# Split attention waits, a router taken from unscaled rows, 16-bit slot comparisons and later waits for row stores in a two-block transformer kernel

## The diff under test

In the attention, bias and row max are taken for even and odd heads separately, each with its own count, and exponentials and turns follow half by half. For tiles with two key blocks the product with the values is now made with the values as the stationary side (64 columns) and 128 moving columns, two heads into the two halves of the partitions; its result is copied, turned back by four transposes, and copied again. Tiles with one key block have their result copied by VectorE instead of ScalarE.
Beside the last projection TensorE turns the unscaled rows `x2` instead of `hrow`. The norm's gain is multiplied into the router's weights once, the products of the eight channel chunks go into four partition quarters and are added by a small product (`pick`), the row's scale and the shift's part are applied in the router block by two VectorE operations. The side steps go up to NT + 2 instead of NT + 4. GpSimd's waits for the row stores stand ahead of the first gather. The slot numbers and the table that they are compared with are bf16, with the token tile as innermost dimension; GpSimd makes that table.

```diff
@@ -1568,15 +1569,16 @@
                 nkey = [2 if (j * P) % length and length > P else 1 for j in range(NT)]
                 ngrp = [2 * n for n in nkey]
                 gsum = [sum(ngrp[:j]) for j in range(NT + 1)]
-                counts = {"sc": NT, "sb": NT, "exp": NT, "tr": gsum[NT], "pt0": gsum[NT] // 2, "pt1": gsum[NT] // 2,
-                          "pv": NT, "og": NT, "nm": NT, "bias": 32}
+                done = [sum(nkey[:j]) for j in range(NT + 1)]
+                counts = {"sc": NT, "sb": 2 * NT, "exp": 2 * NT, "tr": gsum[NT], "pt0": done[NT], "pt1": done[NT],
+                          "pv": done[NT], "og": done[NT], "nm": 2 * NT, "bias": 32}
                 counts.update({f"out{x}": 16 * len(range(x, NT, 3)) for x in range(3)})
...
@@ -1586,37 +1588,37 @@
                                        kk[rows, h // 2, k0:k0 + w], start=True, stop=True)
                     mm.then_inc(sn["sc"], 1)
-                def soft(dve, link, j):
+                def biased(dve, j, par):
                     w = 2 * P - nkey[j] * P
-                    if j == 0:
-                        dve.wait_ge(sn["bias"], bs["bias"] + 32)
-                    dve.wait_ge(sn["sc"], bs["sc"] + j + 1)
-                    if j >= 2:
-                        dve.wait_ge(sn["tr"], bs["tr"] + gsum[j - 1])
-                    for par in range(2):
-                        ins = dve.scalar_tensor_tensor(
-                            sbuf[:, j % 2, par, :, w:], ps[:, 2 * par:2 * par + 2, :].rearrange(
-                                "p a (b k) -> p (a b) k", b=2)[:, :, w:], 0.125,
-                            bias[:, par, :, w:], ALU.mult, ALU.add)
-                        if par == 0:
-                            link(ins)
-                        else:
-                            ins.then_inc(sn["sb"], 1)
-                    dve.wait_ge(sn["sb"], bs["sb"] + j + 1)
-                    if j >= 3 or g:
+                    if par == 0:
+                        if j == 0:
+                            dve.wait_ge(sn["bias"], bs["bias"] + 32)
+                        dve.wait_ge(sn["sc"], bs["sc"] + j + 1)
+                        if j >= 2:
+                            dve.wait_ge(sn["tr"], bs["tr"] + gsum[j - 1])
+                    dve.scalar_tensor_tensor(
+                        sbuf[:, j % 2, par, :, w:], ps[:, 2 * par:2 * par + 2, :].rearrange(
+                            "p a (b k) -> p (a b) k", b=2)[:, :, w:], 0.125,
+                        bias[:, par, :, w:], ALU.mult, ALU.add).then_inc(sn["sb"], 1)
+
+                def row_max(dve, j, par):
+                    w = 2 * P - nkey[j] * P
+                    if par == 0 and (j >= 3 or g):
                         dve.wait_ge(sn[f"out{j % 3}"], bs[f"out{j % 3}"] + 16 * (j // 3))
-                    dve.tensor_reduce(og[:, j % 3, 520:528].rearrange("p (hh two) -> p two hh", two=2),
-                                      sbuf[:, j % 2, :, :, w:], X, ALU.max, negate=True
+                    dve.wait_ge(sn["sb"], bs["sb"] + 2 * j + par + 1)
+                    dve.tensor_reduce(og[:, j % 3, 520 + par:528:2], sbuf[:, j % 2, par, :, w:], X, ALU.max, negate=True
                                       ).then_inc(sn["nm"], 1)
                 def exponentials(act, j):
                     w0 = 2 * P - nkey[j] * P
-                    act.wait_ge(sn["nm"], bs["nm"] + j + 1)
-                    for h in range(HEADS):
-                        part = sbuf[:, j % 2, h % 2, h // 2, w0:]
-                        e = act.activation(part, part, ACT.Exp, bias=og[:, j % 3, 520 + h:521 + h],
-                                           accum_out=og[:, j % 3, 512 + h:513 + h])
-                    e.then_inc(sn["exp"], 1)
+                    for par in range(2):
+                        act.wait_ge(sn["nm"], bs["nm"] + 2 * j + par + 1)
+                        for hh in range(4):
+                            h = 2 * hh + par
+                            part = sbuf[:, j % 2, par, hh, w0:]
+                            e = act.activation(part, part, ACT.Exp, bias=og[:, j % 3, 520 + h:521 + h],
+                                               accum_out=og[:, j % 3, 512 + h:513 + h])
+                        e.then_inc(sn["exp"], 1)
                 def bias_in(gp, ev):
                     gp.wait_ge(S("at_lines"), 48)
...
                     @block.tensor
                     def _(pe):
+                        def pt_copied(pe, w):
+                            j = max(x for x in range(NT) if gsum[x] <= w)
+                            n = w - gsum[j]
+                            x, place = ((0, 0), (1, 0))[n] if nkey[j] == 1 else ((1, 0), (0, 0), (0, 1), (1, 1))[n]
+                            pe.wait_ge(sn[f"pt{x}"], bs[f"pt{x}"] + done[j] + place + 1)
+
                         def output(j):
                             for x in range(2):
-                                pe.wait_ge(sn[f"pt{x}"], bs[f"pt{x}"] + gsum[j + 1] // 2)
+                                pe.wait_ge(sn[f"pt{x}"], bs[f"pt{x}"] + done[j + 1])
                             if j:
-                                pe.wait_ge(sn["og"], bs["og"] + j)
-                            for h in range(HEADS):
-                                for kb in range(nkey[j]):
-                                    mm = pe.matmul(ps[:, 7, h * HD:(h + 1) * HD], pt[:, j % 2, kb, h % 2, h // 2, :],
-                                                   v[:, j + 1 - nkey[j] + kb, h * HD:(h + 1) * HD],
-                                                   start=(kb == 0), stop=(kb == nkey[j] - 1))
+                                pe.wait_ge(sn["og"], bs["og"] + done[j])
+                            if nkey[j] == 1:
+                                for h in range(HEADS):
+                                    mm = pe.matmul(ps[:, 7, h * HD:(h + 1) * HD], pt[:, j % 2, 0, h % 2, h // 2, :],
+                                                   v[:, j, h * HD:(h + 1) * HD], start=True, stop=True)
+                                mm.then_inc(sn["pv"], 1)
+                                return
+                            for m in range(4):
+                                for kb in range(2):
+                                    for a in range(2):
+                                        h = 2 * m + a
+                                        mm = pe.matmul(ps[HD * a:HD * a + HD, 7, m * P:(m + 1) * P],
+                                                       v[:, j - 1 + kb, h * HD:(h + 1) * HD], pt[:, j % 2, kb, a, m, :],
+                                                       start=(kb == 0), stop=(kb == 1))
                             mm.then_inc(sn["pv"], 1)
+
+                        def back(j):
+                            if nkey[j] == 1:
+                                return
+                            pe.wait_ge(sn["og"], bs["og"] + done[j] + 1)
+                            for m in range(4):
+                                tr = pe.transpose(ps[:, 7, m * P:(m + 1) * P], og[:, j % 3, m * P:(m + 1) * P], ident[:, :])
+                            tr.then_inc(sn["pv"], 1)
                         for j in range(NT):
                             if j + 1 < NT:
                                 scores(pe, j + 1)
                             if j:
                                 output(j - 1)
-                            pe.wait_ge(sn["exp"], bs["exp"] + j + 1)
                             for n in range(ngrp[j]):
-                                kb, par = n // 2, n % 2
+                                par, kb = divmod(n, nkey[j])
                                 w = gsum[j] + n
+                                pe.wait_ge(sn["exp"], bs["exp"] + 2 * j + par + 1)
                                 if w >= 3:
-                                    pe.wait_ge(sn[f"pt{(w - 3) % 2}"], bs[f"pt{(w - 3) % 2}"] + (w - 3) // 2 + 1)
+                                    pt_copied(pe, w - 3)
                                 o = (2 - nkey[j] + kb) * P
...
                                 for hh in range(4):
                                     tr = pe.transpose(ps[:, 4 + w % 3, hh * P:(hh + 1) * P],
                                                       sbuf[:, j % 2, par, hh, o:o + P], ident[:, :])
                                 tr.then_inc(sn["tr"], 1)
+                            if j:
+                                back(j - 1)
                         output(NT - 1)
+                        back(NT - 1)
                     @block.vector
                     def _(dve):
-                        link = Link(dve, "dve_link")
+                        def token_rows(j):
+                            dve.wait_ge(sn["pv"], bs["pv"] + done[j + 1])
+                            dve.tensor_copy(og[:, j % 3, 0:512], ps[:, 7, :]).then_inc(sn["og"], 1)
+
+                        def turned(j, n):
+                            par, kb = divmod(n, nkey[j])
+                            w = gsum[j] + n
+                            dve.wait_ge(sn["tr"], bs["tr"] + w + 1)
```

(199 more changed lines are left out.)

24 lines of the change are left out of this document (11 added, 13 removed).

## The computation

```python
# first block: 3 groups of 8 heads, 64 wide, dilations 1, 4, 16; blocks of 128 queries
# against (previous block, current block); numerator, denominator and row max are kept
logits = jnp.einsum('bdhnqc,bdhnkc->bdhnqk', qb, kb) * scale + bias[None, None, :, None]
m = jnp.max(logits, axis=-1)
p = jnp.exp(logits - m[..., None])
s = jnp.sum(p, axis=-1)
num = jnp.einsum('bdhnqk,bdhnkc->bdhnqc', p, vb)

# second block
x = x + g1 * _merge(p, attn_lat, four_lat, w_o_attn[l], w_fourier[l], w_out[l])
h2 = _modulate(_rms(x, norm2_g[l]), sh2, sc2)
x = x + g2 * _expert_choice(h2, *moe_w)

def _expert_choice(h, w_r, w_g, w_u, w_d):
    cap = (CAPACITY_FACTOR * T) // N_EXPERTS          # 128
    logits = jnp.einsum('btd,de->bte', h, w_r)
    aff = jax.nn.softmax(logits, axis=-1)
    gate, idx = lax.top_k(jnp.swapaxes(aff, 1, 2), cap)
    xe = jax.vmap(lambda hb, ib: hb[ib])(h, idx)
    ...
```

## Baseline

| what | value |
|---|---|
| timed runs, median (lowest to highest) | 2952.6 us (2950.39 to 2957.13) |
| the profiled execution's own time | 2939.17 us |
| its span in the trace | 2937.4 us |
| PE busy | 2706.2 us, 92% of the span |
| DVE busy | 1481.4 us, 50% |
| ACT busy | 1058.1 us, 36% |
| POOL busy | 378.6 us, 13% |

### One profiled run, no edit

The page is one execution under the profiler, slowest core; times in us unless marked ns, Lnnn a source line. Parts: engine busy times, 40 slices in busy tenths (PEclk is TensorE's granted clock), DMA queues, the critical chain, the costliest instruction groups (busy, mean ns, idle before and its releaser), DMA issues. The chain is left out here.

```text
span 2937.4 us, 40180 instructions
## 1 busy us (share of the span) xinstructions
PE 2706.2 (92%) x16278; PEld 2207.7 (75%) x16278; DVE 1481.4 (50%) x2201; ACT 1058.1 (36%) x1868; POOL 378.6 (13%) x360
## 2 busy tenths in 40 slices
PE   8999999999899998998799999998999999949997
PEld 5777777777677888797677778867888777838786
DVE  5225543333373414213845242027666664579997
ACT  4114411111223414215226322115666521227775
POOL 0005400000120000001301000013111011113431
PEclk9999999999999999998899999999999999969999
DMA  7554661212321202203634112210000064269997
GB/s 220 200 191 134 186 192 49 74 57 63 109 100 37 80 15 48 83 0 120 199 115 153 47 43 90 85 62 20 2 1 1 3 196 141 115 240 360 378 378 257
DMA packets 261859, 355.96 MB, mean 121 GB/s; under 512 B 54091, under 2 KB 173027, under 8 KB 260268
## 3 DMA queue, kind: packets, MB, share of 16 engines
q1 hardware_dynamic: 212700, 201.17, 21.6%
q0 software_dynamic: 33744, 127.05, 13.3%
q10 hardware_dynamic: 15232, 25.17, 2.4%
HBM read 281.25 MB, written 76.80 MB: 122 GB/s over the span
## 5 line engine op out<-in xcount | busy, mean ns | idle before, releaser
L230 PE MATMUL ps<-h_hi,st_w_lo 128*128 128x512 f32 x880 | 363.7, 413 | 14.1 <-PEq L821 5.7
L232 PE MATMUL ps<-h_hi,st_w_hi 128*128 128x512 f32 x880 | 346.5, 394 | 0.0
L231 PE MATMUL ps<-h_lo,st_w_hi 128*128 128x512 f32 x880 | 346.4, 394 | 0.0
L227 DVE TENSOR_TENSOR ew_lo<-wraw,ew_hi 128x1024 fp32r<-128x1024 f32 x192 | 223.0, 1217 | 9.0 <-ACT ew_hi L224 8.2
L230 PEld LDWEIGHTS ps<-h_hi,st_w_lo 128*128 128x128 f32 x880 | 167.6, 190 | 65.8 <-issue 34.1
L224 ACT ACTIVATE ew_hi<-wraw 128x1024 fp32r<-128x1024 f32 x192 | 191.6, 1057 | 21.5 <-DMA wraw<-w_e_gate 9.2
L232 PEld LDWEIGHTS ps<-h_hi,st_w_hi 128*128 128x128 f32 x880 | 166.9, 190 | 36.1
L231 PEld LDWEIGHTS ps<-h_lo,st_w_hi 128*128 128x128 f32 x880 | 167.6, 190 | 32.5 <-issue 2.4
L227 DVE TENSOR_TENSOR st_w_lo<-wraw,st_w_hi 128x1024 fp32r<-128x1024 f32 x64 | 90.7, 1417 | 179.5 <-ACT st_w_hi L224 178.8
L230 PE MATMUL ps<-h_hi,w_ring_lo 128*128 128x512 f32 (+1 forms) x336 | 134.7, 401 | 2.5 <-DVE h_lo L227 1.5
L231 PE MATMUL ps<-h_lo,w_ring_hi 128*128 128x512 f32 (+1 forms) x336 | 133.6, 398 | 0.0
(11 more groups left out here) (587 smaller groups left out, 6363.0 us busy)
## 6 DMA issues: line engine op xcount, KB each, us to landing
wraw<-w_in SPq DMA_DIRECT2D x98, 512.0 KB, 4.9
wraw<-w_e_gate SPq DMA_DIRECT2D x64, 512.0 KB, 12.6
wraw<-w_e_up SPq DMA_DIRECT2D x64, 512.0 KB, 14.0
wraw<-w_e_down SPq DMA_DIRECT2D x64, 512.0 KB, 13.4
mod_w<-w_mod POOLq DMA_DIRECT2D x12, 2048.0 KB, 9.5
gates<-st_zo ACTq DMA_DIRECT2D x48, 256.0 KB, 2.0
rw_in<-rw_scan POOLq DMA_DIRECT2D x8, 1280.0 KB, 6.4
wraw<-w_out SPq DMA_DIRECT2D x16, 512.0 KB, 5.4
```

Of the source, the lines that this page charges most:

```text
L227: return dve.tensor_tensor(dst, src, hi.bitcast(F32), ALU.subtract)
L230: pe.matmul(out, a[1], b[0], start=first, stop=False)
L231: pe.matmul(out, a[0], b[1], start=False, stop=False)
L232: return pe.matmul(out, a[0], b[0], start=False, stop=last)
```

## Timing with the edit

New time over old: 0.9866, so faster.

The kernel after takes 2910.6 us (2905.5 to 2916.7, 4 runs) against 2951.5 us; the ratio is 0.9866, with a 95% interval of 0.9832 to 0.9900. The profiled execution has a span of 2906.2 us against 2937.4 us, 31.2 us less. The timed difference is larger, 41 us: executions of the same kernel spread over some 20 us (20 runs of the kernel before: 2937.5 to 2958.9, median 2948.9), and the profiled one of before was among the quicker ones.

A forecast was written before the change was run, and what follows sets the result against it. TensorE had hardly a gap in the first attention group; VectorE and ScalarE would bound it next. Savings 12 - 3 - 0.6 + 1.2 + 1 + 8 + 2, about 20 us, were cut to 18: 2934 us, range 2919 to 2947.

The forecast's parts named there:

- The attention's term: Attention blocks: faster values' product saves 0.8 us for each of eleven two-key tiles, about 8; one-key tiles add 2.
- a bound near 6 to 6.5: First attention group: the values' product gets shorter until VectorE and ScalarE, at 6 to 6.5 us per tile, bound it.
- a small extra for one-key tiles: One-key attention tiles, chains of waits: halves gain about 0.3 us each, 3 in all, 1 lost to small operations.
- The shorter tail: End of the last projection: two steps fall out of the tail, 10 us instead of 22, 12 saved.
- the 3 us for more TensorE work: Last projection: 7 turns and 6 router products instead of 5 and 4, plus the sums, cost 3 us.
- the moved waits: End of the last projection: GpSimd's moved store waits free nothing by themselves, but the shorter tail would run into them.
- The comparisons: Slot comparisons, 1.2 us each, should halve: two before the first gather save 1.2 us, later ones 1.
- The way to the other side: Copies and turn back lengthen two-key tiles by 1.5 us, router products cost 7: about 2962 us; slower by over 0.2%: 0.04.

The follow-up runs named there:

- a second kernel: The kernel before with only the changes around the last projection and the router (unscaled rows, scaled weights, 16-bit comparisons, moved waits); 2940.4 us, ratio 0.9970.

## Looking back

### Why the prediction was wrong

The forecast was 2934 us, 18 us saved, in a range of 2919 to 2947; measured were 2910.6 us and 41 us saved. The direction was right, the size was less than half.

- The attention's term was mis-sized, and this is the step that failed. The sum had 10 us: 0.8 for each of the eleven tiles with two key blocks, about 8, and 2 for all tiles with one. With the attention part alone the kernel took 2923.9 us against 2948.9, so it is worth about 24 us; in the traces its three blocks are 8.6, 6.7 and 4.3 us shorter, 19.6 together. The main cause of the measured gain is the step of the tiles in the first two groups. In the first group TensorE, which had no gap there, does the product with the values in 1.97 us instead of 3.79 and is still never kept waiting: a tile fell from 7.47 us to 6.40, 1.07 and not 0.8. In the second group a pair of a one-key and a two-key tile fell at full clock from 12.91 us to 10.99, 1.92 and not 1.1. Seven such tiles and four such pairs are 15.2 us by this estimate, against about 10 in the forecast; the two blocks, at clocks that differ a little, are 15.3 us shorter. The forecast had put VectorE and ScalarE as a bound near 6 to 6.5, which held, and then still counted 0.8.
- The halved waits were taken as a small extra for one-key tiles (0.3 each, minus losses). They are the condition of the rest. With the turned product alone the kernel took 2946.7 us, the same as before (ratio 0.9995): TensorE waited 0.79 us a tile for exponentials, and the step of the first group fell by 0.42 us only. With the halved waits alone it took 2943.3 us, and that step was longer, 8.07 us. Both alone multiply to 0.9968, both together are 0.9918. The timed intervals of these two overlap a little, so it is the steps in the traces that show this.
- How much of the third block's 4.3 us is the change's isn't shown. All its tiles have one key block, and TensorE has the same 304 instructions. At full clock a tile is 0.4 to 0.5 us shorter, where the forecast had 0.3; at the lower clock it takes 7.32 us with either code. With the attention part alone this block took 54.03 us at a clock of 0.75, where before it was 51.75 at 0.79 and after 47.43 at 0.88.
- The 10 us between the 31 traced and the 41 timed go with the granted clock, for which the forecast had no term; this is read from the runs and not tested by one. Its rows came from an execution of 2939.2 us, quicker than the timed median of 2952.6. The old attention code took 182.2 us in one execution and 191.3 in another, with a granted clock of 0.97, 0.83, 0.79 against 0.87, 0.82, 0.73 in the three blocks; in four executions the new code took 158.7, 160.7, 162.7 and 167.7 us. Over whole executions the kernel after and two variants of it, with other waits for the row stores or the last store issued by SyncE, had 0.966 to 0.971 in all 12 runs, the kernel before 0.957 to 0.967 in 32. With the attention part alone it was 0.963 to 0.968, with the other parts alone 0.958 to 0.967. So the whole change comes with a higher clock; which of its parts raises it, and how, isn't shown.
- The shorter tail was forecast as 12 us (10 instead of 22) less 3 us for more work in the projection, 9 in all; the trace has 9.6 from the last addend on, and the projection is no longer than before (88.3 us from its first addend to its last, 89.3 before). That 9 came out near is in part luck, as two errors offset each other: from the last addend to the next block it is 12.2 us and not 10, and the 3 us for more TensorE work didn't come. The router's products of a tile with the scaled weights take 0.65 us, not up to 1.9; they have 32 stationary columns and go to four quarters of the partitions. A timeline of TensorE shows one tile's side work in the kernel after, sums, router products, turns:
```profile
2525.78 0.29 PE L3042 MATMUL ps<-n_pick,n_quarters 128*128 128x16 f32 x2
2526.00 0.65 PE L3057 MATMUL ps<-n_hT,wr_gain 128*32 128x128 f32 x16
2526.57 1.09 PE L3068 MATMUL ps<-ident,x_sum 128*128 128x128 f32 x8
```
 This is 2.0 us a tile against 1.03 + 1.86 before. The Trainium skill says in "TensorEngine Tiling (Array Packing)", section "Key Properties", that different tiles of the array work independently; the 0.65 us for 16 instructions of 128 columns on four quarters, 0.04 each, and the 1.97 us for 32 on two halves, 0.06 each, agree with that, against 2.00 us for 16 turns of 128 columns on the whole array, 0.125 each.
- The tail was held up by something that the forecast hadn't: the router block began 4.3 us after all engines were through. With the last store of rows issued by SyncE instead of GpSimd it began 0.8 us behind VectorE's last row, so it is GpSimd's own transfers that hold the block's end.
- The forecast said that the moved waits free nothing by themselves in the kernel before. No run moved them alone, but its last row store was issued by 2563.8, ten microseconds ahead of the end of TensorE's products at 2573.85. In the shorter tail they were said to matter: with them put back the router block began 1.4 us later, and the time was 2910.4 against 2910.6 us. The moved waits are thus worth 1.4 us of 31.
- The comparisons were to halve, and took 0.69 us instead of 1.22. The sum had 1.2 us for those before the first gather and 1 for later ones. From the first comparison to the first turn of gathered rows the trace has 2.3 us less, as the block before the experts had been kept open by the last of them on VectorE (until 2616.3, the next block began at 2616.6). Nine comparisons in this stretch save 4.8 us of VectorE's time, but the end of this block too now follows GpSimd: VectorE is through at 2584.55, GpSimd's last gather at 2581.72, and the next block begins at 2586.26, 4.5 us behind that gather. The Trainium skill, "VectorE: DVE Perf Modes", section "What auto-detection actually checks", has 16-bit tensors with step one as the condition of the doubled rate for two sources; the trace agrees in direction, with a factor of 1.8 on 128x1024.

The way to the other side, a longer two-key tile through copy, turn back and copy, did not come: with both parts TensorE had no idle row in such a tile of the first group.

### What to carry to other kernels

When the engine that sets a stage's step is made faster, look at once at who delivers its next input, and in what portions: a product that was 1.8 us shorter a tile gave nothing timed until maximum and exponentials came in halves, and halves without the shorter product made the step of the first group longer. Test the parts of a change one by one before one is called the cause or thrown away, and compare steps at the same granted clock.
At the end of a block ask which engine is last and with what. Moving GpSimd's waits gave 1.4 us; issuing its last transfer from SyncE ended the block 4 us earlier in the trace.

### What the runs showed of the hardware

A block in which GpSimd issued the last store ended 4.3 us behind that issue (4.0 in a second kernel), without any wait in the program for the store, 5.7 us with an explicit one, and 0.8 us behind the last computing engine when SyncE issued the store instead. A block whose last transfers are GpSimd's gathers ended 4.5 us behind the last of them.
The granted clock of the same instructions in the same stretch was 0.97 in one execution and 0.87 in another, and the stretch took 64.75 and 70.62 us. Over whole executions the kernel before took 2955 to 2962 us at a clock of 0.957 and 2938 to 2943 at 0.965 to 0.967. A difference under some 10 us between single executions of this kernel says little without that column.
